# A state-space stretch on TensorE: input products issued for two units at a time, modulation sums gathered in one PSUM bank

**Profile.** The page is one execution under the profiler, slowest core; times in us unless marked ns, Lnnn a source line. Parts: engine busy times, 40 slices in busy tenths (PEclk is TensorE's granted clock), DMA queues, the critical chain, the costliest instruction groups (busy, mean ns, idle before and its releaser), DMA issues.

```text
span 4005.4 us, 75139 instructions
## 1 busy us (share of the span) xinstructions
PE 3835.0 (96%) x31164; PEld 3601.1 (90%) x31164; DVE 2413.7 (60%) x3405; ACT 1674.4 (42%) x2349; POOL 804.3 (20%) x595
## 2 busy tenths in 40 slices
PE   7999999999999988999999999999999999999997
PEld 6777778899999988999999999999799999989887
DVE  5999977643777767555555555543333333657556
ACT  4223236644455576333444334432222223243674
POOL 4878774034400000000000000000000002113223
PEclk9999999999999999999999999999999999999999
DMA  5887774355455544555665555522522223223333
GB/s 210 305 304 279 298 294 147 127 191 189 160 192 195 189 138 144 194 193 191 223 226 210 197 201 191 197 106 95 179 95 102 95 97 127 95 74 138 117 106 136
DMA packets 142750, 695.21 MB, mean 174 GB/s; under 512 B 44384, under 2 KB 54752, under 8 KB 62816
## 3 DMA queue, kind: packets, MB, share of 16 engines
q1 hardware_dynamic: 89952, 641.77, 44.6%
q10 hardware_dynamic: 52608, 50.74, 3.8%
HBM read 672.54 MB, written 19.92 MB: 173 GB/s over the span
## 4 chain that ended last, share of the span: by engine, by line
PE 79%; DVE 13%; ACT 3%; issue 3%; DMA 1%; POOL 1%; ACTq 0%; DVEq 0%; SPq 0%; POOLq 0%
PE banks L430 50%; PE banks L2264 17%; DVE w_lo L402 2%; PE banks L2334 1%; DVE pq L1365 1%; PE banks L2170 1%; DVE banks L1355 1%; PE banks L2437 1%; DVE banks L1342 1%; PE banks L2503 1%; PE banks L2478 1%; DVE oh L1605 1%; DVE rq L1401 1%; ACT gw L747 1%; ACT w_hi L394 1%
## 5 line engine op out<-in xcount | busy, mean ns | idle before, releaser
L430 PE MATMUL banks<-h_hi,w_hi 128*128 128x256 f32 x6432 | 1640.8, 282 | 54.1 <-DVE w_lo L402 16.2
L430 PE MATMUL banks<-h_hi,w_lo 128*128 128x256 f32 x6432 | 1615.9, 278 | 0.0
L430 PE MATMUL banks<-h_lo,w_hi 128*128 128x256 f32 x6432 | 1615.5, 278 | 0.0
L394 ACT CAST w_hi<-ring 128x1024 fp32r<-128x1024 f32 x986 | 984.8, 1048 | 1033.4 <-PE banks L430 445.4
L402 DVE TENSOR_TENSOR w_lo<-ring,w_hi 128x1024 fp32r<-128x1024 f32 x810 | 1003.4, 1271 | 518.7 <-ACT w_hi L394 514.5
L430 PEld LDWEIGHTS banks<-h_hi,w_hi 128*128 128x128 f32 x6432 | 1141.9, 190 | 103.3 <-issue 86.0
L430 PEld LDWEIGHTS banks<-h_hi,w_lo 128*128 128x128 f32 x6432 | 1139.7, 189 | 1.2 <-issue 0.2
L430 PEld LDWEIGHTS banks<-h_lo,w_hi 128*128 128x128 f32 x6432 | 1139.8, 189 | 0.0
L402 POOL TENSOR_TENSOR w_lo<-ring,w_hi 128x1024 fp32r<-128x1024 f32 x176 | 446.9, 2544 | 1602.6 <-ACT w_hi L394 1601.2
L2264 PE MATMUL banks<-wp_hi,w_hi 128*128 128x256 f32 x2048 | 566.8, 277 | 5.2 <-DVE wp_lo L1638 5.1
L2264 PE MATMUL banks<-wp_hi,w_lo 128*128 128x256 f32 x2048 | 566.1, 276 | 0.0
(11 more groups left out here) (391 smaller groups left out, 4318.8 us busy)
## 6 DMA issues: line engine op xcount, KB each, us to landing
ring<-in_stream_dram SPq DMA_DIRECT2D x555, 1024.0 KB, 4.8
spare<-in_stream_dram SPq DMA_DIRECT2D x30, 1024.0 KB, 5.7
cst<-in_stream_dram SPq DMA_DIRECT2D x23, 1024.0 KB, 6.3
g_in<-g_out ACTq DMA_DIRECT2D x8, 1024.0 KB, 6.4
g_out<-stage ACTq DMA_DIRECT2D x31, 256.0 KB, 2.6
heads_d<-stg ACTq DMA_DIRECT2D x4, 1024.0 KB, 8.3
hb<-heads_d ACTq DMA_DIRECT2D x8, 512.0 KB, 4.0
X<-in_x_in_dram SPq DMA_DIRECT2D x2, 1024.0 KB, 7.2
```

The source lines that it names most:

```text
L394: act.copy(w_hi[:, t.par, s], weights(t.slot)[:, s]).then_inc(hi_done, 1)
L430: m = pe.matmul(bank(b, e - a, a), w[:, t.par, k], x(k)[:, a:e], start=first and a == 0, stop=last and e == n, skip_group_check=e - a < n)
```

**Old kernel.**

| what | value |
|---|---|
| time, median of 3 runs | 4009.96 us (4005.93 to 4010.44) |
| the profiled execution, its own time | 4007.19 us |
| its span, first to last instruction | 4005.4 us |
| PE / DVE / ACT / POOL busy, share of the span | 96% / 60% / 42% / 20% |
| mean granted TensorE clock | 0.986 of full speed |

**Task.**

```python
bu = jnp.einsum('bsgc,gnc->bsgn', u.astype(jnp.complex64), b_bar)
a = jnp.broadcast_to(lam_bar[None, None], (1, s_, SSM_GROUPS, SSM_STATE))
_, states = lax.associative_scan(_ssm_combine, (a, bu), reverse=reverse, axis=1)
return jnp.real(jnp.einsum('bsgn,gcn->bsgc', states, c_mat))
```

```python
shift, scale, gate = jnp.split(s_lat @ w_mod[layer] + b_mod[layer], 3, axis=-1)
shift_c, scale_c, gate_c = jnp.split(s_ctx @ w_mod[layer] + b_mod[layer], 3, axis=-1)
```

**Change tried.**

`bu` becomes `bu_pair`: for an even unit it computes the input products of that unit and the next one, whose 32 rows lie in neighbouring row groups, in the order real part of both, imaginary part of both. It is issued for every second unit, after `ssm_out`, and waits until both units of the pair before are demodulated. The modulation sums stay in bank 7: each group of four M tiles takes a window of 32 columns of a zero-padded vector (`csp`), so that its two results land in rows of their own and the other rows get zeros added. The bank is copied out twice instead of 24 times, and the transposes are done at once after the first gate tile (`mods_turn`), with a selection matrix `pick` that DVE makes early.

```diff
-        csp = place("csp", [P, KC, 32], F32, Dd)
+        csp = place("csp", [P, KC, 62], F32, Dd)
...
-            def mod_out(b):
-                act.wait_ge(mm_done, Tile("mix", MIX * (b // 3) + mix_at((1, 4, 7)[b % 3], 1)).done())
-                if b:
-                    act.wait_ge(S("mod_turned"), b)
-                act.copy(mtmp[:], bank(7)).then_inc(S("mod_out"), 1)
+            def mod_out(r):
+                act.wait_ge(mm_done, (Tile("mix", MIX * 5 + mix_at(1, 1)), Tile("mix", MIX * 7 + mix_at(7, 1)))[r].done())
+                act.copy(modrows[:, r], bank(7)).then_inc(S("mod_out"), 1)
...
-                mod_out(3 * c0)
+                if c0 == 5:
+                    mod_out(0)
...
-                mod_out(3 * c0 + 1)
...
-                mod_out(3 * c0 + 2)
-            act.wait_ge(S("mod_turned"), 24)
-            for k in range(2):
-                to = modf.rearrange("p (a k c) -> p a k c", k=2, c=24)[:, :, k]
-                m = act.copy(to, bank(k, 192, T).rearrange("p (a k c) -> p a k c", k=2, c=24)[:, :, k])
-            m.then_inc(S("mod_read"), 1)
+            mod_out(1)
...
+            def mods_read():
+                act.wait_ge(S("mod_turned"), 1)
+                act.copy(modf, bank(7, 192)).then_inc(S("mod_read"), 1)
...
+                if j == 2:
+                    mods_read()
...
-                    dve.tensor_copy(csp[:, :, 0:2], cs[:]).then_inc(S("mix_in"), 1)
+                    dve.tensor_copy(csp[:, :, 30:32], cs[:]).then_inc(S("mix_in"), 1)
+                    L(dve.tensor_tensor(pick[:], C("ident", 0, 32), C("ident", 32, 64), ALU.add))
+                    for n in (64, 96):
+                        L(dve.tensor_tensor(pick[:], pick[:], C("ident", n, n + 32), ALU.add))
...
-            def bu(u):
+            def bu_pair(u):
...
-                    pe.wait_ge(S("bu_free"), u - 1)
+                    pe.wait_ge(S("bu_free"), u)
                 d, j = v // 4, v % 4
-                s_ = slice(32 * j, 32 * j + 32)
                 for f in range(2):
-                    m = pe.matmul(bank(4 + u % 2, T, f * T), b_st[s_, c0 % 2, d, f], qku[s_, 20 + c0],
-                                  start=True, stop=True)
-                m.then_inc(S("bu_done"), 1)
+                    for w in range(2):
+                        s_ = slice(32 * (j + w), 32 * (j + w) + 32)
+                        m = pe.matmul(bank(4 + (u + w) % 2, T, f * T), b_st[s_, c0 % 2, d, f], qku[s_, 20 + c0],
+                                      start=True, stop=True)
+                        if f:
+                            m.then_inc(S("bu_done"), 1)
...
             def mod_tile(t, q):
-                if q % 4 == 0 and q:
-                    pe.wait_ge(S("mod_out"), q // 4)
+                if q == 64:
+                    pe.wait_ge(S("mod_out"), 1)
                 pe.wait_ge(tile_loaded[t.slot], t.loaded())
+                a = 30 - 2 * (q // 4 % 16)
                 for j in range(4):
-                    m = pe.matmul(banks[32 * j:32 * j + 32, 7, :], csp[:, 4 * (q % 4) + j], weights(t.slot)[:, 4 * j:4 * j + 4],
-                                  start=(q % 4 == 0), stop=(q % 4 == 3))
+                    m = pe.matmul(banks[32 * j:32 * j + 32, 7, :], csp[:, 4 * (q % 4) + j, a:a + 32], weights(t.slot)[:, 4 * j:4 * j + 4],
+                                  start=(q % 64 == 0), stop=(q in (63, 95)))
...
-            def mod_turn(b):
-                pe.wait_ge(S("mod_out"), b + 1)
-                for n in range(4):
-                    m = pe.matmul(bank(b // 3 % 2, 2, T + 8 * b + 2 * n), mtmp[:, n * P:(n + 1) * P], C("pick", 0, 2), start=True, stop=True)
+            def mods_turn():
+                pe.wait_ge(S("mod_out"), 2)
+                to = bank(7, 192).rearrange("p (b n s) -> p b n s", n=4, s=2)
+                for r, nb in ((0, 16), (1, 8)):
+                    for n in range(4):
+                        m = pe.matmul(to[:, 16 * r:16 * r + nb, n], modrows[:, r, n * P:(n + 1) * P], pick[:, 0:2 * nb],
+                                      start=True, stop=True)
                 m.then_inc(S("mod_turned"), 1)
...
-            bu(1)
...
-                if v in (0, 2, 5) and q:
-                    pe.wait_ge(S("mix_read"), d)
-                    mod_turn(q // 4 - 1)
-                if u + 2 < UNITS:
-                    bu(u + 2)
                 if u and u % 2 == 0:
                     ssm_out(u - 2)
+                if u % 2 == 0 and u + 2 < UNITS:
+                    bu_pair(u + 2)
...
             pe.wait_ge(S("mix_read"), 40)
-            mod_turn(23)
-            pe.wait_ge(S("mod_read"), 1)
             for j in range(12):
                 dense(pe, Tile("gate", j), xh1, xl1)
                 if j == 0:
                     ssm_out(UNITS - 2)
+                    mods_turn()
```

More of the change, by code:

```diff
@@ L246, in build @@
         tab0 = place("tab0", [P, 2, 8, 32], F32, Dd + 89 * K)
+        modrows = place("modrows", [P, 2, 512], F32, Dd + 136 * K + 512)
+        pick = place("pick", [P, 32], F32, Dd + 140 * K + 512)
         us2 = place("us2", [P, T], F32, Dd + 91 * K)
@@ L326, in build @@
         q1 = place("q1", [P, HEADS, T], F32, Dd + 112 * K)
-        csp = place("csp", [P, KC, 32], F32, Dd)
-        mtmp = place("mtmp", [P, 512], F32, Dd + 2 * K)
+        csp = place("csp", [P, KC, 62], F32, Dd)
         modf = mods[:].rearrange("p l m s -> p (l m s)")
@@ L2061, in _ @@
                     pe.wait_ge(S("mix_in"), 2)
-                    bu(0)
+                    bu_pair(0)
             def mod_tile(t, q):
-                if q % 4 == 0 and q:
-                    pe.wait_ge(S("mod_out"), q // 4)
+                if q == 64:
+                    pe.wait_ge(S("mod_out"), 1)
                 pe.wait_ge(tile_loaded[t.slot], t.loaded())
+                a = 30 - 2 * (q // 4 % 16)
                 for j in range(4):
-                    m = pe.matmul(banks[32 * j:32 * j + 32, 7, :], csp[:, 4 * (q % 4) + j], weights(t.slot)[:, 4 * j:4 * j + 4],
-                                  start=(q % 4 == 0), stop=(q % 4 == 3))
+                    m = pe.matmul(banks[32 * j:32 * j + 32, 7, :], csp[:, 4 * (q % 4) + j, a:a + 32], weights(t.slot)[:, 4 * j:4 * j + 4],
+                                  start=(q % 64 == 0), stop=(q in (63, 95)))
                 m.then_inc(mm_done, 1)
-            def mod_turn(b):
-                pe.wait_ge(S("mod_out"), b + 1)
-                for n in range(4):
-                    m = pe.matmul(bank(b // 3 % 2, 2, T + 8 * b + 2 * n), mtmp[:, n * P:(n + 1) * P], C("pick", 0, 2), start=True, stop=True)
+            def mods_turn():
[5 more added lines that the diff above has]
+                                      start=True, stop=True)
                 m.then_inc(S("mod_turned"), 1)
```

**Outcome.** Run time went up by 1.1%.

The changed kernel takes 4052.45 us (median of 4 runs, 4051.81 to 4053.71); the kernel before, beside it, 4010.2 us (4 runs, 4005.93 to 4011.64). The ratio is 1.0108 (95% interval 1.009 to 1.0125): 42 us slower. Forecast were 4040 us and 4016 to 4060.

The account below looks back on a forecast made before the run. VectorE was taken to bound the stretch; 11.0 for early turns plus 25.3 for late ones, less 5 softening, less 2.25, plus 1.5 at the end gave +30.5 us on 4009.96: 4040 us, range 4016 to 4060.

Parts of the forecast that it names:

- The stretch runs at VectorE's pace, TensorE's savings are worth nothing: In the stretch, some 50 us of TensorE time saved gains nothing, because VectorE hides it.
- Rival 4: TensorE is the bound after all, so its saved work counts: together -48, 3962 us; chance 0.02.
- The wait that moves: bu_pair(6) waits for demod(5), so TensorE idles some 9 us in seven chunks and D5 comes late.
- The pair: Two units' input products in neighbouring row groups on TensorE: 1.33 us a pair, ends 1.06 and 2.12.
- Rival 3: Row groups do not overlap: a pair costs 2.12 us, +5.6 on the forecast, 4046 us; chance 0.16.
- The clock: After TensorE's idle the low clock makes it 3.5 us later, between 1.7 and 6.1.
- Four early turns at 2.75 us: In a chunk's first four turns VectorE waits 2.75 us each for the next D0's cast, 11.0 us in sum.
- the margin of 0.75: Next D0's cast ready at 339.4, VectorE wants it at 340.15: margin falls from 10 us to 0.75.
- Three late turns at 8.1 us, 1.0 more in the last: In the last three turns next D0's load waits for D5's slot (M5's in the last): 25.3 us.
- Softening, 5 of at most 11.6 us: With a late cast VectorE's half of next D0's subtraction runs first and alone: 5 us back, ends 0 and 11.6.
- The end: First gate tile behind the M tiles: 2.25 us saved; mods_turn ahead of the second gate tile: 1.5 lost.
- Rivals 1 and 2: 1: late cast lets seven subtractions run alone, 3998 us, chance 0.07; 2: VectorE's pace as before, 4009 us, chance 0.07.

Follow-up runs that it names:

- experiment 1: Changed kernel without its pairing: sums gathered in bank 7, input products unit by unit at their old place and wait; 4012.17 us, ratio 1.0008.
- experiment 3: Changed kernel with one pair in four, that for v = 6 and 7, issued behind D5; 4014.05 us, ratio 1.0007.
- Experiments 7 and 8: GpSimd's half second (7), both halves on VectorE (8); gathering alone, experiment 3's kernel, kernel before: 4015.75, 4022.2, 4019.98 us; 3998.03, 4005.87, 3996.01 us.
- experiment 4: Kernel before with one wait changed: bu(u) for v = 6 waits for demod of v = 5 instead of v = 4; 4077.82 us, ratio 1.0166.
- experiment 5: Changed kernel with 76 unread matmuls filling TensorE's wait ahead of the v = 6 pair in the first seven chunks; 4044.11 us, ratio 1.0084.
- experiment 6: Changed kernel with slot 6 given up three chunks earlier, so three more next-D0 loads use D5's slot; 4064.11 us, ratio 1.0129.

**Why the prediction was right, step by step.**

- *The stretch runs at VectorE's pace, TensorE's savings are worth nothing.* Shown: experiments 1 and 3 take the work out of TensorE and leave the time where it was. Rival 4 is out (its terms add up to 49 us, not 48). Experiments 7 and 8 add what the prediction had not: the pace is VectorE's together with GpSimd's, as 3.65 us less of VectorE's work left the chunk as long, and taking GpSimd's subtractions away shortened it.
- *The wait that moves decides.* Shown from both sides: it alone gives a loss (experiment 4), and without it the rest of the change gives none (experiment 3). TensorE's idle time is 11.4 us, not 9. It ends `ssm_out` sooner, as `bu(5)` and `bu(6)`, 1.06 us each, no longer stand ahead of it. On VectorE's side two changes nearly cancel: the phases take 10.6 us instead of 8.3, as two of their instructions meet GpSimd instead of one, and D5's subtraction ahead of them takes 1.37 us instead of 3.21. Experiment 4 shows a step that I had passed over, and that the change avoids: what stands behind D5 in TensorE's queue.
- *The pair.* Taken as 1.33 us; it takes 1.06, from 269.53 to the M tile's start at 270.59 in experiment 5: two row groups cost no more than one. The Trainium skill ("TensorE: Matmul & The Clock Gate", Part 3) says that matmuls in different row groups run side by side, and the trace agrees; its 2 us smaller sum was the better term. Rival 3 is out.
- *The clock.* The lag was taken as 3.5 us and measures 2.5. Of 42 us some 8 to 10 are the clock's, so it makes the loss larger and is not its cause. Experiment 5 also shows a step that I left out: in the early turns the load of the next D0 waits for the slot of the second M4 tile, and M4 is late as well (in the changed kernel's trace SP issues a ring load at 279.24, right behind that tile). With the clock up, this load comes last.
- *Four early turns at 2.75 us.* They measure 1.39, 1.43, 1.75 and 2.41 (7.0 in all for 11.0). The smaller lag less the margin of 0.75 gives 1.75; that this fits so well is partly luck, as 0.57 us of the third wait and 1.08 of the fourth are the load's.
- *Three late turns at 8.1 us, 1.0 more in the last.* They measure 6.48, 6.52 and 8.75 (21.75 for 25.3), mostly by the lag. That the slot does it is shown by experiment 6.
- *Softening, 5 of at most 11.6 us.* VectorE's busy time fell by 11.1 us. But the place was wrong: in the subtraction of the next D0, which I had in mind, 1.66 us are won, and the coefficients behind it lose 1.79 (2.62 us for 0.83). The gain is in D2 and D3 (the dense tiles beside v = 2 and 3), whose subtractions take 1.2 to 1.5 us instead of 2.8 to 3.0 in most chunks, as VectorE comes to them first or alone.
- *Not in the prediction.* Two waits: for the casts of tiles other than the next D0 (50.8 less 28.7, so 22.1 us, for at most 8.0 before) and for GpSimd's rotations (10.2 us more). They add 24 us. Experiment 3 shows whose they are only in part: with D5 on time the rotations' waits are back at 3.9 us, but VectorE still waits 15.7 us for casts, 12.7 of them behind 543 us. So some of these waits come from the pairs' other places; which, stays open.
- *The end.* 2.25 us saved and 1.5 lost were forecast. VectorE's last wait is 3.3 us shorter in the changed kernel; by experiment 1, which has the same end without the late D5, the stretch ends 1.5 us earlier and the gate tiles give 1.4 back. `mods_turn` takes 1.89 us for its sixteen passes, less than the 2.1 that two turns of eight would take: that it writes in pairs of values 32 bytes apart cost nothing that shows.
- *The chunks.* Forecast were 63 to 64 us and then 67 to 69. They take 64.0 to 67.1, then 68.2, 67.8 and 74.1. In that last one VectorE waits 8.75 us for the next D0 and 6.0 us for two other casts.
- *Rivals 1 and 2.* VectorE's waits leave no room for either: its gain of 11.1 us is there, under 50 us of idle time.

So the mechanism, its place and its sign were right. Sizes were off both ways: 30.5 forecast, less 7.6 in the turns, less 6.1 of softening, plus 24.3 of waits left out, less 1.1 at the end (1.9 saved for 0.75), makes 40.0, and the reciprocal is 40.4 us later. That the forecast came within 12 us is in part luck: its own terms as measured come to 16 us of the 30.5, and the 24 us that it left out made up for that.

**What to carry to other kernels.**

Before two instructions are merged, look at what each waited for: the merged one waits for the later, and everything behind it in an in-order queue waits along. The price is not the wait but what hangs on the next thing in the queue; here one of four places did nearly all the harm, and moving that one behind the dense tile took the loss away but for a few microseconds. On an engine that isn't the limit, saved work buys nothing, so look first at the one that is: the edit that helped left this change out and took work away from GpSimd.

**What the runs showed of the hardware that was not expected.**

- VectorE and GpSimd exclude each other in subtractions from SBUF to SBUF: VectorE's half takes 1.22 us alone and 2.8 to 3.2 when GpSimd's, 2.37 us long, is already under way, so two halves on one engine (2.83 us) are faster than one half on each. The Trainium skill ("SBUF — State Buffer", SBUF: two separate sides) describes a port pair of the two that is held for a whole instruction, with the other engine blocked; the trace agrees. VectorE's instructions on PSUM kept their 0.67 to 0.69 and 1.27 us beside GpSimd.
- Eight passes of TensorE in two row groups (a pair) took 1.06 us from start to next start, as four in one (a single product) did.
- A fill of 76 matmuls that nobody reads, in a wait of TensorE, kept the granted clock at 1.00 in the chunk shown, where it was 0.50 without them, and made the changed kernel 8 us faster by the medians.
